# Eight-core decoder block: constants and gate weights on GpSimd's queue, idle products on TensorE, groups 0 and 1 reordered

## What was changed

- The constants and the gate weights, which SyncE's queue loaded between the key weights and the decay-key weights, are loaded by GpSimd's queue; the two copies of the low-rank weight get a semaphore of their own.
- TensorE runs ten products of the identity with itself before the first tokens.
- In group 0 the squares of the rows, the scale of the rows and its spreading come later, behind the key weights and the keys.
- The steps of groups 0 and 1 are put in another order on TensorE, ScalarE and VectorE; the transposed weights of group 0 (cols0) come before the decay keys of group 1.
- ScalarE instead of VectorE copies the six sums of group 0 from PSUM to px.

```diff
--- before.py
+++ after.py
@@ -114,8 +114,8 @@
 
 
 USES = [("XFa", 0, 2), ("XFb", 1, 2), ("K010", 3, 1), ("K230", 2, 1), ("rbc0", 0, 1), ("gates0", 1, 1),
-        ("XGa", 3, 2), ("XGb", 2, 2), ("gk0", 0, 1), ("z0", 1, 1), ("K011", 3, 1), ("gk1", 2, 1), ("rbc1", 0, 1),
-        ("gates1", 1, 1), ("cols0", 0, 1), ("gkT0", 0, 2), ("K231", 1, 1), ("KT0", 3, 2), ("z1", 0, 1),
+        ("XGa", 3, 2), ("XGb", 2, 2), ("gk0", 0, 1), ("z0", 1, 1), ("K011", 3, 1), ("cols0", 0, 1), ("gk1", 2, 1), ("rbc1", 0, 1),
+        ("gates1", 1, 1), ("gkT0", 0, 2), ("K231", 1, 1), ("KT0", 3, 2), ("z1", 0, 1),
         ("G00", 2, 1), ("G10", 1, 1), ("H00", 3, 1), ("H10", 2, 1), ("H20", 1, 1), ("H30", 0, 1), ("n0", 3, 1)]
 for _g in range(2, G_OWN + 1):
 
@@ -328,8 +328,8 @@
         act_step, dve_step, pool_step = sem("act_step"), sem("dve_step"), sem("pool_step")
 
         ident_made = sem("ident_made")
-        wg_in, gain_in, wg_zero, gates_added, gate_w = (
-            sem(n) for n in ("wg_in", "gain_in", "wg_zero", "gates_added", "gate_w"))
+        wg_in, wa_in, gain_in, gates_added, gate_w = (
+            sem(n) for n in ("wg_in", "wa_in", "gain_in", "gates_added", "gate_w"))
         rows_in = [sem(f"rows_in{k}") for k in range(2)]
         half_rows_in = [sem(f"half_rows_in{k}") for k in range(2)]
         wgk_in = [sem(f"wgk_in{k}") for k in range(2)]
@@ -457,27 +457,12 @@
                 load_pair(half)
             for k in range(2, KT // 2):
                 load_pair(k)
-            load_pad(0)
-            sp.wait_ge(wg_zero, 1)
-            small = [(gains[:, N_ATT, :], A["xattn_norm_g"]),
...
-            assert len(small) == N_CONST
-            for dst, src in small:
-                sp.dma_start(dst, src).then_inc(const_in, 16)
-            for to, col, n in ((R_I, C_MI, HEADS), (R_F, C_MF, HEADS), (R_A, C_GA, RANK)):
-                sp.dma_start(wg_raw[:, :, to:to + n], A["w_in"][:, col:col + n].rearrange("(k p) n -> p k n", p=P))\
-                    .then_inc(wg_in, 16)
             for half in range(2):
                 cut = slice(half * KT // 2, (half + 1) * KT // 2)
                 sp.dma_start(wgk_raw[:, cut, :], A["w_in"][half * D // 2:(half + 1) * D // 2, C_GK:C_GK + 256]
                              .rearrange("(k p) n -> p k n", p=P)).then_inc(wgk_in[half], 16)
             load_rows(1)
+            load_pad(0)
             load_pad(1)
             for n in range(PAIRS, STREAM):
                 kind, g, k = EARLY_PAIRS[n]
@@ -519,11 +504,25 @@
                 ins = nc.gpsimd.memset(side[:, :, 0:HALO].bitcast(F32), 0.0)
             ins.then_inc(halo_ready, 1)
             link(nc.gpsimd.memset(wa2[:], 0.0))
-            nc.gpsimd.memset(wg_raw[:], 0.0).then_inc(wg_zero, 1)
+            link(nc.gpsimd.memset(wg_raw[:], 0.0))
             link(nc.gpsimd.memset(ones[:], 1.0))
             link(nc.gpsimd.memset(rbc[:, 0, 0:HALO], 0.0))
             link(nc.gpsimd.memset(small4[:], 0.0))
             nc.gpsimd.memset(ones_r[:].bitcast(F32), 1.0).then_inc(const_made, 1)
+            for to, col, n in ((R_I, C_MI, HEADS), (R_F, C_MF, HEADS), (R_A, C_GA, RANK)):
+                pool.dma_start(wg_raw[:, :, to:to + n], A["w_in"][:, col:col + n].rearrange("(k p) n -> p k n", p=P))\
+                    .then_inc(wg_in, 16)
+            small = [(gate_b[R_I:R_I + HEADS, :], A["mlstm_i_b"].rearrange("(h o) -> h o", o=1)),
+                     (gate_b[R_F:R_F + HEADS, :], A["mlstm_f_b"].rearrange("(h o) -> h o", o=1)),
+                     (conv_b[:], A["conv_b"]), (conv_w[:], A["conv_w"]), (ba[:], A["gla_ba"]),
+                     (gains[:, N_ATT, :], A["xattn_norm_g"]), (gains[:, N_MLP, :], A["mlp_norm_g"]),
+                     (gains[:, N_MEM, :], A["mem_norm_g"]), (gains[:, N_HEAD, 0:HEADS], A["mlstm_norm_g"]),
+                     (gains[:, N_HEAD, HEADS:], A["gla_norm_g"])]
+            assert len(small) == N_CONST
+            for dst, src in small:
+                pool.dma_start(dst, src).then_inc(const_in, 16)
+            for first in (0, G_PART):
+                pool.dma_start(wa2[first + R_A:first + R_A + RANK, :], A["gla_wa2"]).then_inc(wa_in, 16)
             def xt_low(g):
                 for k in range(KT // 2):
                     n = EARLY_AT["xt", g, k]
@@ -728,11 +727,10 @@
 
             for k in range(KT // 2):
                 turned_high(0, k)
-                if k == 1:
-                    rows_squares(0)
                 early_high(wk_hi, range(k, k + 1))
                 if k == 2:
-                    guess(("group", 0))
+                    rows_squares(0)
+            guess(("group", 0))
             act.wait_ge(gate_w, 1)
             run(wg[:, :, 0:G_PART], wg_raw[:], ACT.Copy).then_inc(gate_w_hi, 1)
             for kt in range(KT):
@@ -796,14 +794,25 @@
             filled(act, "KT0", 2)
             conv_start("K011", 0, kc, HEADS)
             split_keys(0)
+            decay_logs(1)
+
+            def first_sum(use, j):
+                filled(act, use)
+                run(px[:, j, :], both(use), ACT.Copy).then_inc(free_of(use), 1)
+
+            first_sum("G00", 0)
             weights(1)
-            decay_logs(1)
+            first_sum("G10", 1)
             conv_start("K231", 1, kc, HEADS)
             decay_exps(1)
+            first_sum("H00", 2)
+            rows_squares(2)
+            first_sum("H10", 3)
+            guess(("group", 2))
             xt_high(2)
-            rows_squares(2)
-            guess(("group", 2))
+            first_sum("H20", 4)
             key_silus(1)
+            first_sum("H30", 5)
             for g in range(2, G_OWN):
                 split_rows(g - 1)
                 row_logs(g)
@@ -1081,7 +1090,7 @@
 
             def row_scale(which, into):
 
-                if which[0] != "group" or which[1] < 3:
+                if which[0] != "group" or which[1] == 0:
                     variance(which)
                 dve.wait_ge(norm_guess, NORM[which] + 1)
                 link(stt(out=y1[:], in0=y0[:], scalar=-0.5, in1=y0[:], op0=ALU.mult, op1=ALU.mult))
@@ -1211,11 +1220,8 @@
 
             def add_state(use, j, g, scale):
                 filled(dve, use)
-                if g == 0:
-                    ins = copy(px[:, j, :], both(use))
-                else:
-                    ins = stt(out=px[:, j, :], in0=px[:, j, :], scalar=scale, in1=both(use), op0=ALU.mult, op1=ALU.add)
-                ins.then_inc(free_of(use), 1)
+                stt(out=px[:, j, :], in0=px[:, j, :], scalar=scale, in1=both(use), op0=ALU.mult, op1=ALU.add)\
+                    .then_inc(free_of(use), 1)
 
             dve.wait_ge(gain_in, 16)
 
@@ -1230,10 +1236,9 @@
             for k in range(KT // 2):
                 turned_low(0, k)
                 early_low(wk_hi, wk_lo, range(k, k + 1))
-                if k == 2:
-                    row_scale(("group", 0), rstd2[0])
-                    dve.wait_ge(const_made, 1)
-                    diagonals(rstd2[0])
+            row_scale(("group", 0), rstd2[0])
+            dve.wait_ge(const_made, 1)
+            diagonals(rstd2[0])
             dve.wait_ge(wg_in, 16 * 3)
             tt(wg_raw[:], wg_raw[:], over(gains[:, N_MIX, :].unsqueeze(2), [P, KT, G_PART]), ALU.mult)\
                 .then_inc(gate_w, 1)
@@ -1302,33 +1307,29 @@
             decay_mins(0)
             gla_key("gk0", 1, 0)
             next_maximum(0)
+            decay_sums(0)
+            variance(("group", 1))
+            conv_taps(0, 0, kc, HEADS)
+            weights_out(0)
             next_scale(1)
-            decay_sums(0)
+            conv_taps(0, 1, kc, HEADS)
             rbc_out(1)
-            conv_taps(0, 0, kc, HEADS)
             gate_sums(1)
-            weights_out(0)
-            conv_taps(0, 1, kc, HEADS)
             conv_in("K011", 1, 0)
+            split_rows(0)
             low_gla_keys(0)
-            split_rows(0)
             conv_in("K231", 1, 1)
             weigh_keys(0)
             gla_key("gk1", 1, 1)
+            decay_mins(1)
             gate_scans(1)
             new_maximum(1)
-            decay_mins(1)
-            next_maximum(1)
-            add_gla(0, 0)
             conv_taps(1, 0, kc, HEADS)
             decay_sums(1)
-            add_gla(1, 0)
-            add_head(0, 0)
+            next_maximum(1)
             conv_taps(1, 1, kc, HEADS)
-            add_head(1, 0)
+            variance(("group", 2))
             next_scale(2)
-            for h in range(2, HEADS):
-                add_head(h, 0)
             add_keys(0)
             for g in range(2, G_OWN):
                 rbc_out(g)
@@ -1832,26 +1833,27 @@
                     ins.then_inc(full_of(use), 1)
 
             pe.wait_ge(ident_made, 1)
+            for n in range(WARM):
+                mm(pair[3][:, 0, 0:P], ident[:], ident[:], start=True, stop=True)
             turn_tokens(0, 0)
             first_keys(range(0, 2))
             turn_tokens(0, 1)
-            first_keys(range(2, 6))
```

(9 more changed lines are left out.)

## What the kernel has to compute

```python
h = rmsnorm(x, mix_norm_g[l])
u = h @ w_in[l]
mq, mk, mv, mo, mi, mf, gq, gk, gv, gr, ga = jnp.split(u, IN_SPLIT_IDX, axis=-1)
qk = jax.nn.silu(causal_conv(jnp.concatenate([mq, mk], axis=-1), conv_w[l], conv_b[l]))
log_i = (mi + mlstm_i_b[l]).astype(f32)
log_f = jax.nn.log_sigmoid((mf + mlstm_f_b[l]).astype(f32))
...
log_a = jax.nn.log_sigmoid((ga @ gla_wa2[l] + gla_ba[l]).astype(f32)) / GLA_TAU
# chunk by chunk, for the mLSTM and (with log_a) for the gated linear attention:
C_new = decay[..., None, None] * C + jnp.einsum('bhsd,bhse->bhde', wk, vc)
n_new = decay[..., None] * n + jnp.sum(wk, axis=2)
...
x = x + jnp.concatenate([h_m, h_g], axis=-1) @ w_out[l]
```

## Where the time went without the edit

| what | value |
|---|---|
| time, median of 3 runs (range) | 761.59 us (760.64 to 777.51) |
| profiled execution, its own time | 762.44 us |
| its span on the slowest core, all cores | 760.3 us, 754.7 to 760.3 |
| PE (TensorE matmul) busy | 731.5 us, 96% |
| DVE (VectorE) busy | 545.5 us, 72% |
| ACT (ScalarE) busy | 420.6 us, 55% |
| POOL (GpSimd) busy | 114.3 us, 15% |
| PE busy in the first five slices of 19 us, in tenths | 5, 8, 8, 8, 7 |
| PE busy in slices 6 to 39, in tenths | 9 each |

### One profiled run, no edit

The page is one execution under the profiler, slowest core; times in us unless marked ns, Lnnn a source line. Parts: engine busy times, 40 slices in busy tenths (PEclk is TensorE's granted clock), DMA queues, the critical chain, the costliest instruction groups (busy, mean ns, idle before and its releaser), DMA issues.

```text
span 760.3 us, 12317 instructions; the slowest of 8 cores (754.7 to 760.3 us)
## 1 busy us (share of the span) xinstructions
PE 731.5 (96%) x4898; PEld 663.6 (87%) x4898; DVE 545.5 (72%) x935; ACT 420.6 (55%) x751; POOL 114.3 (15%) x170
## 2 busy tenths in 40 slices
PE   5888799999999999999999999999999999999996
PEld 5887598989898988899988898999889999999985
DVE  3858977878787877987448888676756866666564
ACT  5555635454636273646655665576646766555552
POOL 1001314141405140720640001010000000000000
PEclk9999999999999999999997999999999999999999
DMA  7421214131211203262242336563655566656641
GB/s 177 110 57 56 57 57 54 59 55 59 57 57 46 67 2 104 80 186 95 92 167 80 90 112 216 173 189 114 194 160 173 183 186 191 183 184 206 197 140 56
DMA packets 51721, 89.74 MB, mean 118 GB/s; under 512 B 7280, under 2 KB 14544, under 8 KB 51536
## 3 DMA queue, kind: packets, MB, share of 16 engines
q1 hardware_dynamic: 51232, 87.38, 39.5%
q0 software_dynamic: 288, 1.57, 0.6%
q10 hardware_dynamic: 144, 0.00, 0.0%
HBM read 87.89 MB, written 1.05 MB: 117 GB/s over the span
## 4 chain that ended last, share of the span: by engine, by line
PE 56%; DVE 4%; ACT 0%; issue 0%; DVEq 0%
PE pair L1687 17%; PE pair L1688 17%; PE pair L1689 17%; DVE kc L1175 1%; PE pair L2021 1%; PE pair L1940 1%; DVE px L1217 1%; PE pair L1955 1%; DVE w_lo L1367 1%; PE pair L2008 0%; PE pair L2035 0%; PE pair L2096 0%; PE pair L2039 0%; PE pair L2077 0%; PE pair L2076 0%; ACT rows L637 0%
## 5 line engine op out<-in xcount | busy, mean ns | idle before, releaser
L1367 DVE SCALAR_TENSOR_TENSOR w_lo<-raw,gains,w_hi 128x512 fp32r<-128x512 f32 x176 | 131.0, 777 | 50.3 <-ACT w_hi L637 50.0
L637 ACT ACTIVATE w_hi<-raw,gains 128x512 fp32r<-128x512 f32 x176 | 121.3, 719 | 64.9 <-PE pair L1689 61.4
L1687 PE MATMUL pair<-xt_hi,w_hi 128*128 128x256 f32 (+1 forms) x384 | 108.1, 282 | 0.5 <-DVE px L1217 0.4
L1688 PE MATMUL pair<-xt_lo,w_hi 128*128 128x256 f32 (+1 forms) x384 | 107.9, 281 | 0.0
L1689 PE MATMUL pair<-xt_hi,w_lo 128*128 128x256 f32 (+1 forms) x384 | 107.7, 281 | 0.0
L1365 DVE TENSOR_TENSOR w_lo<-raw,w_hi 128x512 fp32r<-128x512 f32 x80 | 55.0, 692 | 48.7 <-ACT w_hi L637 48.7
L637 ACT ACTIVATE w_hi<-raw 128x512 fp32r<-128x512 f32 x80 | 50.3, 631 | 55.0 <-PE pair L1689 55.0
L1687 PE MATMUL pair<-xt_hi,wk_hi 128*128 128x260 f32 x256 | 75.2, 294 | 2.1 <-DVE wk_lo L1104 1.6
L1687 PEld LDWEIGHTS pair<-xt_hi,w_hi 128*128 128x128 f32 x384 | 72.3, 188 | 1.3 <-DVE px L1217 0.6
L1689 PE MATMUL pair<-xt_hi,wk_lo 128*128 128x260 f32 x256 | 73.1, 285 | 0.0
L1688 PE MATMUL pair<-xt_lo,wk_hi 128*128 128x260 f32 x256 | 73.0, 285 | 0.0
(11 more groups left out here) (340 smaller groups left out, 1875.4 us busy)
## 6 DMA issues: line engine op xcount, KB each, us to landing
raw<-in_w SPq DMA_DIRECT2D x64, 512.0 KB, 4.8
raw<-in_w_in SPq DMA_DIRECT2D x28, 512.0 KB, 4.4
raw<-in_xt SPq DMA_DIRECT2D x24, 260.0 KB, 4.5
xr<-in_xrows SPq DMA_DIRECT2D x4, 1024.0 KB, 5.0
raw<-in_wk_x SPq DMA_DIRECT2D x8, 512.0 KB, 4.2
raw<-in_w_out SPq DMA_DIRECT2D x8, 512.0 KB, 4.7
raw<-in_wq_x SPq DMA_DIRECT2D x8, 512.0 KB, 4.2
raw<-in_wv_x SPq DMA_DIRECT2D x8, 512.0 KB, 5.1
```

The source lines that it names most:

```text
L637: return nc.scalar.activation(to, src, func, **kw)
L1367: ins = stt(out=w_lo[:, n % RING, :], in0=src, scalar=gains[:, gain, kt:kt + 1], in1=hi, op0=ALU.mult, op1=ALU.subtract)
L1687: mm(dst, left_hi, right_hi, start=start, stop=False, skip_group_check=True)
L1688: mm(dst, left_hi, right_lo, start=False, stop=False, skip_group_check=True)
```

## Forecast, written ahead of the run

TensorE was taken as the bound, with idle time to win only in the first 95 us. Waits of 8.8 us, half of 1.5 us for warm products and 1 us of clock, minus 1.5 us, gave about 9 us: 752 us, between 745 and 760.

## Timing with the edit

Change in run time: -1.4%.

The kernel took 750.58 us (median, 750.43 to 751.42), against 761.41 us for the kernel before on the same chip: a ratio of 0.9855 with a 95% interval of 0.984 to 0.9871. That is 1.4% faster, some 11 us. Averaged over the eight cores of the profiled execution the span fell from 757.7 to 747.1 us. In some executions of the kernels one die or both run longer at a lower clock; the ratios and all ranges of times here leave these out.

A forecast was written before the change was run, and what follows sets the result against it.

The forecast's parts named there:

- TensorE is full behind, so nothing gives the gain back: Behind the first 95 us TensorE is at 90% or more of nearly every slice, so nothing there should give the gain back.
- The loads: Start: group 1's rows, loaded ahead of fifteen small loads instead of behind them, should land in time, saving TensorE's 2.8 us wait.
- the prediction's own counter-case: Start: gate weights' pieces delay it some 6 us, ScalarE holds the sums' banks as long as VectorE; about 765 us, no separate chance.
- the clock behind it: TensorE not cooling at the second wait, the one for group 1's rows, may give another 1 us.
- The idle products: First 24 key products: warm products may save 1.5 us if TensorE's clock stays up through the token wait; half counted.
- The row scale of group 0 ahead of the gate weights: On VectorE the scale now precedes the gate weights' split, for which the gate product waits: minus 1.5 us.
- The wait for cols0: TensorE's 2.4 us wait for group 0's transposed weights goes, since they are made and read out earlier.
- The wait for the bank of group 1's decay keys (gk1): Of TensorE's 2.6 us wait about one stays, because VectorE must weigh the keys first; 1.6 us gained.
- The sums of group 0: ScalarE's copying brings VectorE sooner to group 2's diagonals; about 2 of 3.9 us, as H20's bank and low parts then limit.

## Afterwards

### Why the prediction was right, and where its steps were not

The prediction said 752 us, and 750.58 us was measured. The side and the size are right, but the sum reached them with terms that are off in both directions, and that these nearly cancel was luck.

- **Main cause.** The kernel became 1.4% faster because TensorE, which bounds it, waits less while groups 0 and 1 run, between 48 and 90 us. The steps of that stretch took 41.0 us from the spreading of group 1's scale to the gate product of group 2, and 31.5 us after, 9.5 of the 10.6 us by which the mean span of the cores fell. Three things carry it. That ScalarE copies the sums of group 0 takes four copies, 4.8 us, off VectorE's list ahead of the diagonals that TensorE waits for at the end of the sums: with VectorE copying again the stretch was 3.6 us longer and the kernel took 754.1 to 755.4 us. The earlier transposed weights (cols0): with these late again the stretch was 2.5 us longer and the kernel took 752.9 to 754.6 us. With both undone it took 756.3 to 756.7 us. The other 3.8 us come from the remaining orders together. The traces place 1.9 us of them in the sums, where a collision of VectorE and GpSimd became smaller (below), and 1.1 us ahead of the sums, where a shorter wait for a bank lies; none of these was undone in a run of its own.

- **"TensorE is full behind, so nothing gives the gain back": right.** From the gate product of group 2 to the end the mean core took 668.2 us before and 667.2 us after.

- **The loads: mis-sized, and partly the prediction's own counter-case.** It counted 2.8 us for the wait for group 1's rows and 1 us for the clock behind it. The 2.8 us were those of the slowest core; the eight cores waited 0.6 to 2.8 us, 1.6 us on average. The clock fell behind that wait on the slowest core alone. And the small loads on GpSimd's queue delayed the key weights that run beside them, which the prediction had only as its strongest way to the other side: the first gate product came 1.2 us later, and with the small loads back on SyncE's queue 0.4 us. Holding back the large loads behind the key weights did not help (ScalarE's waits for them stayed at 4.4 to 6.5 us), putting the small ones back on SyncE's queue did (1.4 to 3.5 us). So the move of the loads was worth nothing that the times show: with it undone the kernel took 750.3 and 751.9 us. The Trainium skill (DMA: Bandwidth & Descriptors, Issuing engines are not separate DMA queues) says that DMAs run on the same 16 engines and interleave whichever engine started them; the trace agrees, with the second pair of key weights split at 13.7 us on average with GpSimd's loads beside them and at 12.2 us with SyncE's behind them.

- **The idle products: the term of 0.75 us is there, but it does not reach the time.** The prediction took half of the 1.5 us that 24 key products would save at full pace, if TensorE's clock stayed up through the wait ahead of them. It stayed up on one core of eight, with 2.95 us for the 24. On average they took 4.24 us, against 4.98 before and 4.95 with the idle products alone left out, so the size is right in the key products. But TensorE then waits for the key weights: from the first key product to the first gate product it took 16.3 us with and without the idle products. Without them the kernel took 750.9 to 752.4 us, no difference that the interval shows.

- **The row scale of group 0 ahead of the gate weights: its 1.5 us were not isolated, and look too large.** TensorE waits 0.7 us for the split gate weights ahead of the first gate product, where it did not wait before. With the small loads back on SyncE's queue that product was 0.4 us late in all. No run put the scale back alone.

- **The wait for cols0, 2.4 us: nearly right.** TensorE needed 5.3 us ahead of the transposed decay keys before and 2.9 after; 0.7 us of this had to be paid earlier, as the products that make cols0 only moved ahead. **The wait for the bank of group 1's decay keys (gk1), 1.6 us: right**, it fell from 2.6 to 0.9 us.

- **The sums of group 0, 2 us: the step that failed most, by its size.** Of the 3.9 us that TensorE waited at the end of the sums for group 2's diagonals, the prediction counted about 2, since it expected the next gate product to be held by a bank and by the low parts of group 2's tokens. The stretch from the first product of the sums to that gate product fell from 25.0 to 19.4 us, 5.5 us; the wait for diagonals fell to 1.5 us and the one for the low parts was 0.3 us at most. The engine that it named was right: VectorE set the end of this stretch, at work for 22.7 of 23.8 us before and for 16.4 of 19.0 us after. Two things were left out. First, the 3.9 us were not all that TensorE lost there: on two cores it also waited 2.1 us for banks that VectorE had yet to copy out, and on five its granted clock fell behind the 2.6 us wait ahead of the sums, to 0.66 over five microseconds on core 0, so that its products took 1.6 us longer and that wait shrank to 0.5 us. On all seven the stretch up to the diagonals took 23.8 to 23.9 us, so this fall of the clock itself cost nothing. Second, the 3.9 us did not arise behind VectorE's copies alone: three steps of group 2's scale took 0.75 to 1.22 us instead of 0.16 while GpSimd split group 2's tokens. The new order on ScalarE lets GpSimd begin later, and even with VectorE copying the sums that wait was 2.3 us on core 0. The Trainium skill (SBUF — State Buffer, Who interferes with whom) says that a VectorE instruction with two inputs in SBUF contends with a GpSimd instruction that reads SBUF; the trace agrees, with 1.21 us beside GpSimd and 0.16 us without it for the same product of two columns.

- **The clock behind the 3.9 us wait: not in the prediction.** On seven cores the granted clock fell there too, to 0.66 over five microseconds on core 0, and TensorE took 23.5 to 23.9 us from the gate product of group 2 to the sums of group 1, against 22.1 us on the core where it stayed up. After the change it stays up, and this stretch takes 22.8 us, 0.7 us less than before on average.

So the start was predicted about 3 us too good, and the sums 3.5 us too poor; another 1.0 us came behind them, 0.7 of it in the stretch where the clock no longer falls. The rest of that is less than executions differ there: without the idle products the part from the gate product of group 2 to the end took 668.0 us with the same steps.

### What to carry to other kernels

Price a wait, or a fall of the clock, by the engine that ends the stretch. In the sums TensorE lost 1.6 us of its own work at the lower clock, and the stretch did not get longer, because VectorE set its end; behind them, where no such engine held it, a fall cost 1.4 to 1.8 us. Take the size of a DMA wait, and what a few products gain, from all cores and not from the slowest one: the slowest cores showed the idle products to gain nothing, and the mean of eight showed 0.7 us. When an engine is relieved of copies, look also at what its small steps collide with: three steps on two columns lost about 2.7 us beside GpSimd, more than a copy of a whole sum costs.

### What the runs showed of the hardware

- The same short waits end in a fall of TensorE's clock on some cores and not on others: with cols0 late, waits of 1.0 and 0.4 us were followed by a clock of 0.50 on core 0, and by 1.00 on core 4.
- Ten idle products of 4.6 us ahead of the first transposes shorten products behind a wait of 2.5 us: 24 of them took 4.24 us on average over the cores, against 4.95 us without.
- Fifteen small loads on GpSimd's queue, under 0.2 MB together, slowed the large loads on SyncE's queue: ScalarE waited 4.4 to 6.2 us for the key weights beside them, and 1.4 to 3.5 us with the small loads behind the key weights on SyncE's queue.
- Two diagonals that take 0.48 us together took 2.60 us beside GpSimd's split of the tokens.
